# Gate and w_ukv loads of a decoder layer in 512 KB pieces, each behind a count of the products

## The chip, the cores and the metric

The kernel runs on all 8 cores of one Trainium2 chip. Each core runs the same program on its own data and no core waits for another. The time is the device time of the slowest core in microseconds (us). Each core has a matrix engine (TensorE, PE in the profile; PEld is its weight load), VectorE (DVE), ScalarE (ACT), GpSimd (POOL) and SyncE (SP), which here does nothing but issue DMA transfers from HBM to the on-chip memory. Sixteen DMA engines per core carry all transfers. The engines run side by side and meet at semaphores.

## The reference

One layer of a decoder over 512 tokens with 1024 channels, in float32. `xn` is the normed input; one projection of it gives the inputs of two token mixers and two gates:

```
h   = x + W_out( sigmoid(gA) * RWKV7(xn) + sigmoid(gB) * MLA(xn) )
out = h + PEER(RMSNorm(h))
```

RWKV7 is a recurrence with a delta rule over 8 heads of 64 channels. For each token the state S is updated as `S = S * w + (S @ -kk) (kk * a) + v k` and read with `r`. MLA is causal attention with 8 heads whose q, k and v are made from small latents by the weights `w_ukv`, `w_uq_nope` and `w_uq_pe`. The gates gA and gB are `xn` times a 1024 x 2048 matrix, `w_gate`. PEER picks 128 of 16384 single-neuron experts for each token (8 heads, 16 each) and gathers their rows of 8 KB from HBM.

## The kernel before

Core c computes the 64 tokens that end at 64 (c + 1). It does the recurrence over all the tokens before them too, in 8 chunks of 64 tokens, so each core does equal work. The trunk is one program order per engine, written out by hand; an engine waits at a semaphore until its count is reached. The stages in the order of time:

- Input projection (L451, L467), until about 105 us.
- Pair products (matmul lines L567, L576, L618, L630): the chunks' products of k, b, r and v in four groups g of eight units. Counts: `RV_done` and `KV_done` go up by one for each group, to GR = 4.
- Inversion (L587, later L567): a triangular matrix of each unit is inverted by levels, doubling the block size. Step n does `first_product(n)`, which raises `x_done`, and `second_product(n - 2)`, which raises `t_done`; there are 20 of each. A product is 32 matmuls of 64x64, so a step is mostly a pair of 64 matmuls from L587. Between them ScalarE copies the first product out of PSUM (L1092, `x_out`), VectorE adds the second one (L1378, `t_out`) and transposes it (L1145, L1146), and ScalarE moves one half home (L1027, `tt_out`). GpSimd makes the level masks (L1514, `level_ready`) in the first half of the stage. `beside_inverse(n)` puts MLA's products between the steps: `v_tile` and `k_pair` need `w_ukv`, `q_up` and `qpe_up` the two `w_uq` tensors.
- Scan (L838 and the lines after it): the eight chunks in order, with attention and the 16 `gate_piece` calls in between (L785). Piece n multiplies by half of `w_gate[f]`, f = n // 2. `sa_done` and `gate_done` go up in this stage.
- The tail of the trunk: `mla_w_o` (L869, tensors `w_b`), `rw_w_o` (`w_a`), `w_out`, and the addition of `x_own`.
- PEER: queries, top 16 by VectorE, the gathers of 64 rows for each of 128 partitions, a token and half of the heads (L1768), and the products with them (L1748, L1628).

What sets the order of the weight loads is one list in SP's program. SP issues a transfer, or stops at a wait; all that stands behind a wait waits with it. Many buffers are reused, so that most waits there are needed to keep a load from overwriting something. In the kernel before, the list from the end of the projection to the scan reads as follows: w_ukv (1 MB), gate 0 (1 MB) and x_own (256 KB) at once when the last projection tile is done; w_uq_nope after the last KV product; w_uq_pe and gate 1 after the last RV product; gate 2 when all level masks are made; gate 3 after four first products; gate 4 after the k and v products; gate 5 after qpe_up; mask and norm2 rows after 8 first products; gate 6 after 12, gate 7 after 16; the four mla_w_o tiles after all 20.

## Time and profile before

| | |
|---|---|
| Median of 3 runs | 516.41 us (515.52 to 518.52) |
| The profiled execution | 516.24 us |
| Its span on core 0, the slowest | 514.4 us (506.1 to 514.4 over the cores) |
| PE busy | 379.3 us (74%) |
| DVE busy | 307.3 us (60%) |
| ACT busy | 147.3 us (29%) |
| q0, the gathers: share of the 16 DMA engines | 38.2% |
| q1, the loads issued by SP | 25.0% |

All rows below are of this one execution, and of core 0 where no other is named; times count from its first instruction. A busy PE is not a PE at its peak, since matmuls are pipelined. The granted clock is TensorE's alone: 1.00 is 2.4 GHz and 0.50 is 1.2 GHz. In a row of the timeline the first number is the start, the second how long the group took, and the bracket at the end how long the engine was idle before it and what ended that; "issue" means that the profile shows nothing it waited for.

### The profile page before, as it was taken

What the parts mean: (1) busy time and instruction counts of PE and PEld (TensorE: products, weight loads), DVE (VectorE), ACT (ScalarE), POOL (GpSimd) and SP (SyncE); (2) the same over time, 40 slices, a digit from 0 to 9 for tenths busy, and PEclk for the clock granted to TensorE, in tenths of its full rate; (3) what the DMA queues carried; (4) which work ended last, traced back from release to release, by engine and by line L of the source; (5) the groups of instructions that cost most, each with busy time, mean ns of one, the idle gap of its engine ahead of it and who ended that gap; (6) DMA issues with size and microseconds to landing.
All of it is one profiled execution on the core that took longest, in us unless ns stands there. A gap on an engine that the chain in (4) does not pass through costs nothing. (4 is left out here: it accounts for less than half of the span.)

```text
span 514.4 us, 9191 instructions; the slowest of 8 cores (506.1 to 514.4 us)
## 1 busy us (share of the span) xinstructions
PE 379.3 (74%) x3744; PEld 173.3 (34%) x3744; DVE 307.3 (60%) x671; ACT 147.3 (29%) x319; POOL 124.6 (24%) x125
## 2 busy tenths in 40 slices
PE   1998979888799587889986885066666566666656
PEld 0555434478457366545532432011111011111111
DVE  2588859947824478466542399996454444454444
ACT  3268792434446444212120213111000000000000
POOL 3860000000592000000000027348444334340000
PEclk9998989998999855599999889569555555555566
DMA  8725233150415522422699419999999999999994
GB/s 237 233 61 187 82 124 114 51 184 5 129 50 196 177 84 84 164 92 75 238 310 326 191 26 311 326 345 343 343 341 348 318 330 347 340 348 344 338 321 176
DMA packets 20346, 111.10 MB, mean 216 GB/s; under 512 B 2480, under 2 KB 2864, under 8 KB 10064
## 3 DMA queue, kind: packets, MB, share of 16 engines
q0 software_dynamic: 9504, 67.11, 38.2%
q1 hardware_dynamic: 10384, 43.17, 25.0%
q8 instruction: 30, 0.49, 0.4%
q10 hardware_dynamic: 416, 0.23, 0.2%
q14 instruction: 12, 0.10, 0.1%
HBM read 110.24 MB, written 0.26 MB: 215 GB/s over the span
## 5 line engine op out<-in xcount | busy, mean ns | idle before, releaser
L1628 PE MATMUL ps<-arena 128*64 128x512 f32 x256 | 112.4, 979 | 81.4 <-DVE arena L1741 81.4
L1748 DVE CUSTOM_DVE_ANT_0 arena<-arena 128x1024 f32<-128x1024 f32 x64 | 78.4, 1225 | 79.7 <-DMA arena<-in_peer_uv_dram,arena 79.5
L1768 POOL DMA_INDIRECT arena<-in_peer_uv_dram,arena x62 | 71.3, 1150 | 223.4 <-DVE arena L1722 146.7
L1628 PEld LDWEIGHTS ps<-arena 128*64 128x64 f32 x256 | 20.7, 193 | 173.1 <-issue 173.1
L1667 ACT ACTIVATE arena<-arena 128x1 f32<-128x1 f32 x64 | 13.0, 203 | 162.1 <-DVE arena L1748 162.1
L451 PE MATMUL ps<-arena 128*128 128x65 f16 (+2 forms) x408 | 52.3, 289 | 5.4 <-DVE arena L1152 5.4
L1514 POOL TENSOR_TENSOR arena<-arena,consts 128x512 f32<-128x512 f32 x20 | 25.7, 1316 | 94.2 <-PE ps L495 76.1
L451 PEld LDWEIGHTS ps<-arena 128*128 128x128 f16 (+1 forms) x408 | 26.7, 101 | 33.9 <-issue 10.4
L587 PE MATMUL ps<-arena 64*64 64x64 f32 x1152 | 29.4, 267 | 11.2 <-issue 4.9
L587 PEld LDWEIGHTS ps<-arena 64*64 64x64 f32 x1152 | 26.1, 176 | 23.6 <-issue 14.7
L467 PE MATMUL ps<-arena 128*128 128x512 f32 x48 | 23.4, 645 | 10.5 <-DVE arena L1161 10.5
L1378 DVE TENSOR_TENSOR arena<-ps,arena 128x512 f32<-128x512 f32 x16 | 11.1, 692 | 28.3 <-PE ps L587 28.2
L1152 DVE SCALAR_TENSOR_TENSOR arena<-arena 128x1024 f16<-128x1024 f32 (+1 forms) x18 | 20.4, 1132 | 8.6 <-ACT arena L918 8.6
L1092 ACT ACTIVATE arena<-ps 128x512 f32<-128x512 f32 x20 | 11.9, 596 | 37.5 <-PE ps L587 33.1
L1741 DVE TENSOR_SCALAR arena<-consts,arena 128x64 f32<-128x64 f32 x64 | 19.8, 310 | 0.0
L918 ACT ACTIVATE arena<-arena 128x1024 f16<-128x1024 f32 (+1 forms) x18 | 17.5, 978 | 3.8 <-DMA arena<-in_w_in_dram 3.8
L1574 PE MATMUL ps<-arena 128*64 128x512 f32 x64 | 17.8, 707 | 0.0
L1027 ACT ACTIVATE arena<-arena 64x256 f32<-64x256 f32 x40 | 16.6, 415 | 3.9 <-DVE arena L1314 3.2
L467 PEld LDWEIGHTS ps<-arena 128*128 128x128 f32 x48 | 9.7, 207 | 21.9 <-DVE arena L1161 11.0
L785 PE MATMUL ps<-arena 128*64 128x512 f32 x64 | 16.8, 613 | 0.0
L567 PE MATMUL ps<-arena 64*64 64x64 f32 x256 | 13.0, 268 | 2.4 <-DVE arena L1425 2.3
L567 PEld LDWEIGHTS ps<-arena 64*64 64x64 f32 x256 | 11.7, 178 | 8.0 <-issue 8.0
(310 smaller groups left out, 538.4 us busy)
## 6 DMA issues: line engine op xcount, KB each, us to landing
arena<-in_w_in_dram SPq DMA_DIRECT2D x19, 512.0 KB, 4.2
arena<-in_w_gate_dram SPq DMA_DIRECT2D x8, 1024.0 KB, 8.2
arena<-in_w_q_dram SPq DMA_DIRECT2D x8, 1024.0 KB, 17.7
arena<-in_w_out_dram SPq DMA_DIRECT2D x8, 512.0 KB, 5.7
arena<-in_xT_dram SPq DMA_DIRECT2D x8, 256.0 KB, 7.1
arena<-in_mla_w_o_dram SPq DMA_DIRECT2D x4, 512.0 KB, 7.0
arena<-in_rw_w_o_dram SPq DMA_DIRECT2D x4, 512.0 KB, 4.0
arena<-in_peer_uv_dram,arena POOLq DMA_INDIRECT x66, 46.8
```

The source lines that it names most:

```text
L451: last = pe.matmul(ps[0:m, bank_of(name), 0:cols.stop - cols.start], w[:, part_of(name), f, 0:m], xs[:, f, cols], start=f == 0 and w is w_ ...
L467: last = pe.matmul(ps[:, bank_of(TILES[n])], ring[n % NRAW][:, f], xw[:, f], start=f == 0, stop=f == KT - 1)
L567: last = pe.matmul(ps[HALF[e], bank_, q * C:(q + 1) * C], stationary[HALF[e], s_at + q], moving[HALF[e], m_at + q], start=True, stop=True)
L587: last = pe.matmul(ps[out, bank_ + b, i * C:(i + 1) * C], stationary[rows, s_at + q], moving[rows, m_at + q], start=True, stop=True)
L918: act.activation(w_hi[:, part_of(name), :, 0:tile_m(name)], tile_raw(name), ACT.Copy, scale=SCALE).then_inc(w_hi_ready, 1)
L1152: dve.scalar_tensor_tensor(w_lo[:, part_of(name), :, 0:m], tile_raw(name), SCALE, w_hi[:, part_of(name), :, 0:m], ALU.mult, ALU.subtract). ...
L1514: pool.tensor_tensor(group(dst, g), group(AabT, g), level_mask(f"level{level}_t", slice(0, P), GP), ALU.mult).then_inc(level_ready, 1)
L1574: last = pe.matmul(ps[HALF[b], 1 + l % 2], hwT[:, i, HALF[b]], k.w_q[l][b][:, i], start=i == 0, stop=i == 3)
L1628: last = pe.matmul(ps[HALF[b], 5 + b], weights[:, j % 4], rows[s][:, D + b * T:D + (b + 1) * T], start=False, stop=j == PICKS - 1)
L1741: dve.tensor_scalar(weights[:, j % 4], fold, acts[:, j:j + 1], gates[:, j:j + 1], ALU.mult, ALU.mult).then_inc(weight_ready, 1)
L1748: dve.tensor_tensor_reduce(junk, rows[s][:, 0:D], xrep, 1.0, 0.0, ALU.mult, ALU.add, dots[:, j:j + 1]).then_inc(dot_done, 1)
L1768: pool.indirect_dma_start(rows[s], None, io["peer_uv"], bass.IndirectOffsetOnAxis(ap=index[:, j:j + 1], axis=0)).then_inc(row_ld[s], 16)
```

## The change

Every gate load and the w_ukv load is made in two halves of 512 KB: `gate_load` takes one side (columns 0 to 1023, or 1024 to 2047) at a time, and `paced_gate_load(f, n)` waits for `x_done` to reach n before the first side and n + 1 before the second. The second half of w_ukv and the halves of gate 0 wait for one more RV product each. The waits for x_done of the later gates are shifted by one count so that each half has its own. The x_own load moves from the start of the pair products to behind gate 6. The mla_w_o tiles wait for `sa_done` as well, two for 1 and two for 2. The readers wait for 32 in place of 16 on the gate and w_ukv semaphores, since each now has two transfers, and `q_up` waits for 32 in place of 48, since x_own is no longer ahead of it.

```diff
+            def gate_load(f, sides_=(0, 1)):
+
+                for side in sides_:
+                    cols = slice(side * D, (side + 1) * D)
+                    sp.dma_start(w_gate[f][:, cols], io["w_gate"][f][:, cols]).then_inc(gate_ld[f], 16)
+
+            def paced_gate_load(f, n):
+
+                for side in range(2):
+                    sp.wait_ge(x_done, n + side)
+                    gate_load(f, (side,))
+
             sp.wait_ge(tile_done, NT)
-            sp.dma_start(w_ukv, io["w_ukv"]).then_inc(ukv_ld, 16)
-
-            def gate_load(f):
-                sp.dma_start(w_gate[f], io["w_gate"][f]).then_inc(gate_ld[f], 16)
-
-            gate_load(0)
-            sp.dma_start(k.x_own, io["x_own"]).then_inc(up_ld, 16)
+            sp.dma_start(w_ukv[:, 0], io["w_ukv"][:, 0]).then_inc(ukv_ld, 16)
+            sp.wait_ge(RV_done, 1)
+            sp.dma_start(w_ukv[:, 1], io["w_ukv"][:, 1]).then_inc(ukv_ld, 16)
+            sp.wait_ge(RV_done, 2)
+            gate_load(0, (0,))
+            sp.wait_ge(RV_done, 3)
+            gate_load(0, (1,))
             sp.wait_ge(KV_done, GR)
             sp.dma_start(w_uqn, io["w_uq_nope"]).then_inc(up_ld, 16)
             sp.wait_ge(RV_done, GR)
+            sp.wait_ge(x_done, 1)
             sp.dma_start(w_uqp, io["w_uq_pe"]).then_inc(up_ld, 16)
-            gate_load(1)
+            paced_gate_load(1, 2)
             sp.wait_ge(level_ready, GR * len(A_level))
             sp.wait_ge(tt_out, GR)
-            gate_load(2)
-            sp.wait_ge(x_done, GR)
-            gate_load(3)
+            paced_gate_load(2, GR)
+            paced_gate_load(3, GR + 2)
             sp.wait_ge(k_done, PAIRS)
             sp.wait_ge(v_done, TT)
-            gate_load(4)
+            paced_gate_load(4, 2 * GR)
             sp.wait_ge(mla_pe, MLA_PE["qpe_up"])
-            gate_load(5)
-            sp.wait_ge(x_done, 2 * GR)
+            paced_gate_load(5, 2 * GR + 2)
+            sp.wait_ge(x_done, 3 * GR)
             sp.dma_start(mask, io["mask"]).then_inc(mask_ld, 16)
             for b in range(2):
                 sp.dma_start(k.norm2_rows[HALF[b]], io["norm2_rows"][b:b + 1].to_broadcast([C, T])).then_inc(mask_ld, 16)
-            sp.wait_ge(x_done, 3 * GR)
-            gate_load(6)
-            sp.wait_ge(x_done, 4 * GR)
-            gate_load(7)
+            paced_gate_load(6, 3 * GR + 1)
+            sp.wait_ge(x_done, 3 * GR + 3)
+            sp.dma_start(k.x_own, io["x_own"]).then_inc(up_ld, 16)
+            paced_gate_load(7, 4 * GR + 1)
             sp.wait_ge(x_done, 5 * GR)
             sp.wait_ge(tt_out, NX + GR)
             for j in range(RT):
+                if j % 2 == 0:
+                    sp.wait_ge(sa_done, j // 2 + 1)
                 sp.dma_start(w_b[j], io["mla_w_o"][j * P:(j + 1) * P, :]).then_inc(w_b_ld, 16)
```

The order of SP's queue (engine SP), at the start of the pair products, before. The names are the tensors that the transfers fill and the semaphores that SP waits for.

```order
L363 DMA arena<-in_w_ukv_dram 128x2048 [waits trunk_tile_done]
L366 DMA arena<-in_w_gate_dram 128x2048
L369 DMA arena<-in_x_own_dram 128x512
L371 DMA arena<-in_w_uq_nope_dram 128x1536 [waits trunk_KV_done]
L373 DMA arena<-in_w_uq_pe_dram 128x768 [waits trunk_RV_done]
```

The same place on SP with the change:

```order
L375 DMA arena<-in_w_ukv_dram 128x1024 [waits trunk_tile_done]
L377 DMA arena<-in_w_ukv_dram 128x1024 [waits trunk_RV_done]
L366 DMA arena<-in_w_gate_dram 128x1024 [waits trunk_RV_done] x2
L383 DMA arena<-in_w_uq_nope_dram 128x1536 [waits trunk_KV_done]
L386 DMA arena<-in_w_uq_pe_dram 128x768 [waits trunk_x_done,trunk_RV_done]
```

The three transfers that stood behind one wait are one now, and x_own is gone from here.

SP's queue in the inversion and up to the mla_w_o tiles, before:

```order
L366 DMA arena<-in_w_gate_dram 128x2048
L366 DMA arena<-in_w_gate_dram 128x2048 [waits trunk_tt_out,trunk_level_ready]
L366 DMA arena<-in_w_gate_dram 128x2048 [waits trunk_x_done]
L366 DMA arena<-in_w_gate_dram 128x2048 [waits trunk_v_done,trunk_k_done]
L366 DMA arena<-in_w_gate_dram 128x2048 [waits trunk_mla_pe]
L386 DMA arena<-in_mask_dram 128x512 [waits trunk_x_done]
L388 DMA arena<-in_norm_rows_dram 64x512 x2
L366 DMA arena<-in_w_gate_dram 128x2048 [waits trunk_x_done] x2
L396 DMA arena<-in_mla_w_o_dram 128x1024 [waits trunk_tt_out,trunk_x_done]
L396 DMA arena<-in_mla_w_o_dram 128x1024 x3
```

And with the change:

```order
L366 DMA arena<-in_w_gate_dram 128x1024 [waits trunk_x_done] x2
L366 DMA arena<-in_w_gate_dram 128x1024 [waits trunk_x_done,trunk_tt_out,trunk_level_ready]
L366 DMA arena<-in_w_gate_dram 128x1024 [waits trunk_x_done] x3
L366 DMA arena<-in_w_gate_dram 128x1024 [waits trunk_x_done,trunk_v_done,trunk_k_done]
L366 DMA arena<-in_w_gate_dram 128x1024 [waits trunk_x_done]
L366 DMA arena<-in_w_gate_dram 128x1024 [waits trunk_x_done,trunk_mla_pe]
L366 DMA arena<-in_w_gate_dram 128x1024 [waits trunk_x_done]
L398 DMA arena<-in_mask_dram 128x512 [waits trunk_x_done]
L400 DMA arena<-in_norm_rows_dram 64x512 x2
L366 DMA arena<-in_w_gate_dram 128x1024 [waits trunk_x_done] x2
L403 DMA arena<-in_x_own_dram 128x512 [waits trunk_x_done]
L366 DMA arena<-in_w_gate_dram 128x1024 [waits trunk_x_done] x2
```

Each half has a wait of its own. No instruction of the other engines moves; on TensorE only the counts that three waits ask for differ.

## Rows read from the trace of the kernel before

**Rows 1.** The page, 40 slices: granted clock, DMA engines' busy share, rate.

```profile
PEclk9998989998999855599999889569555555555566
DMA  8725233150415522422699419999999999999994
GB/s 237 233 61 187 82 124 114 51 184 5 129 50 196 177 84 84 164 92 75 238 310 326 191 26 311 326 345 343 343 341 348 318 330 347 340 348 344 338 321 176
```

**Rows 2.** Spans and clocks of the cores.

```profile
core 0: 514.4 us, clock 0.777
...
core 7: 506.1 us, clock 0.789
```

**Rows 3.** Stretches: PE, PEld, DVE, ACT, POOL busy, clock, DMA share, GB/s.

```profile
172.00:175.30 3.30, 0.53 (x18) 0.42 (x19) 2.19 (x4) 1.54 (x4) 0.00 (x0) 1.00 0.68 228
...
176.80:215.00 38.20, 33.05 (x700) 24.64 (x701) 25.20 (x40) 15.95 (x32) 0.00 (x0) 0.50 0.28 98
```

**Rows 4.** Waits of PE, 160 to 180 us, core 7: total, times, longest.

```profile
PE ps L587 <- issue: 5.7, 2, 5.4
```

**Rows 5.** Timeline of PE, 164.5 to 182 us.

```profile
168.06 0.82 PE L587 MATMUL ps<-arena 64*64 64x64 f32 x35 [0.83 <-issue]
...
169.80 1.16 PE L587 MATMUL ps<-arena 64*64 64x64 f32 x64
172.17 0.53 PE L587 MATMUL ps<-arena 64*64 64x64 f32 x18 [1.21 <-ACT arena L1092]
176.77 1.55 PE L587 MATMUL ps<-arena 64*64 64x64 f32 x46 [4.07 <-issue]
```

**Rows 6.** DMA queues: whole run, 166.8 to 174.2, 174.2 to 175.5, 106 to 215.

```profile
q8 instruction: 30, 0.49, 0.4%
...
q1 hardware_dynamic: 524, 2.34, 94.7%
...
q8 instruction: 1, 0.02, 5.5%
...
q8 instruction: 17, 0.28, 1.0%
```

**Rows 7.** SP's queue, 157 to 170 us: issue time, how long, what.

```profile
157.65 9.33 SPq L366 DMA_DIRECT2D arena<-in_w_gate_dram  x4
167.02 0.43 SPq L386 DMA_DIRECT2D arena<-in_mask_dram  x1
```

**Rows 8.** Timeline of PE, pair products, core 0 and then core 7.

```profile
112.18 0.88 PE L495 MATMUL ps<-arena,consts 128*128 128x64 f32 x6
...
122.52 1.16 PE L457 MATMUL ps<-consts,small 128*128 128x128 f32 x8 [0.51 <-DVE arena L1309]
...
110.55 0.88 PE L495 MATMUL ps<-arena,consts 128*128 128x64 f32 x6
...
119.03 1.16 PE L457 MATMUL ps<-consts,small 128*128 128x128 f32 x8 [0.16 <-DVE arena L1309]
```

**Rows 9.** Timeline of PE and DVE later in the inversion.

```profile
179.79 1.73 DVE L1345 RECIPROCAL arena<-arena 128x128 f32<-128x128 f32 x2
...
185.35 1.75 DVE L1352 RECIPROCAL arena<-arena 128x256 f32<-128x256 f32 x1 [0.56 <-ACT arena L1082]
...
193.02 0.69 DVE L1378 TENSOR_TENSOR arena<-ps,arena 128x512 f32<-128x512 f32 x1 [0.72 <-PE ps L587]
193.74 0.45 DVE L1145 STREAM_TRANSPOSE arena<-arena 128x256 f32<-128x256 f32 x1
...
193.82 1.99 PE L587 MATMUL ps<-arena 64*64 64x64 f32 x64 [0.86 <-DVE arena L1378]
```

**Rows 10.** Stretch of core 2 ahead of its stall, columns as rows 3.

```profile
169.80:173.20 3.40, 1.91 (x86) 1.45 (x83) 2.28 (x6) 3.28 (x9) 0.00 (x0) 1.00 0.98 374
```

**Rows 11.** The scan's L838 on cores 0 and 7: durations, first and last start.

```profile
L838 PE MATMUL ps<-arena x128: 218/218/365, 215.0 to 259.8; 64*64 64x64 f32 x128
...
L838 PE MATMUL ps<-arena x128: 218/218/268, 208.8 to 254.2; 64*64 64x64 f32 x128
```

More of the change, by code:

```diff
@@ L666, in q_up @@
                 pe.wait_ge(v_out, TT)
-                pe.wait_ge(up_ld, 48)
+                pe.wait_ge(up_ld, 32)
                 for i in range(PAIRS):
@@ L703, in v_tile @@
                 if t == 0:
-                    pe.wait_ge(ukv_ld, 16)
+                    pe.wait_ge(ukv_ld, 32)
                     pe.wait_ge(mla_dve, MLA_DVE["kvd1"])
@@ L776, in gate_piece @@
                 f, side = divmod(n, 2)
-                pe.wait_ge(gate_ld[f], 16)
+                pe.wait_ge(gate_ld[f], 32)
                 if n == 0:
```

## The prediction

> **What bounds the kernel now.** The page comes first: the granted clock drops to half in slices 15 to 17 (180 to 219 us), behind two slices in which the DMA engines are busy in bursts (digit 5), and from slice 25 on those engines stand at 9 [rows 1]. The late part is bound by its gathers, and nothing here touches them; the dip in the middle is the question. The eight cores differ by 8 us, core 0 is the slowest, core 7 one of the fastest [rows 2]. Then the stretches: from 176.8 to 215.0 us, the second part of the inversion, TensorE ran at 0.50, so at 1.2 GHz, and was busy 33.05 of 38.20 us, VectorE 25.20 [rows 3].
>
> Why did the clock fall? Of the waits of PE between 160 and 180 us, one has no other engine as its cause: L587 waits for "issue", on core 7 for 5.7 us, 5.4 of them at once [rows 4]. The timeline of core 0 puts it inside one product of 64 matmuls: 18 go out at 172.17, the other 46 at 176.77, after 4.07 us; a smaller wait of 0.83 us lies likewise inside a product at 168.06 [rows 5]. No semaphore stands between two matmuls of one product, so PE lacks not data but instructions. The DMA view agrees: queue q8, of the kind "instruction", carries 30 packets with 0.49 MB in the whole run. PE has 3744 matmuls and as many weight loads, 7488 / 30 = 250 to a packet, so q8 is PE's. From 166.8 to 174.2 us q8 moved nothing, and q1, the weights, filled 94.7% of the engines; between 174.2 and 175.5 one q8 packet moves, and PE goes on at 176.77 [rows 5, 6]. SP had queued four gate loads of 1 MB from 157.65 on (the four ended by the end of that row's 9.33 us) and the mask and norm2 rows right behind at 167 [rows 7]. The clock was 1.00 from 172.0 to 175.3, with only 18 matmuls in it, and 0.50 from 176.8 on [rows 3].
>
> The Trainium skill ("Runtime: NRT & Kernel Launch", Instruction fetch mechanics) says that an engine refills 256 instructions at a time while it runs the current block, and that the cost is mostly hidden; the packets of this trace agree with the block, and the 4.07 us do not agree with "hidden".
>
> **The change part by part.** Nine transfers of 1 MB (w_ukv, eight gates) become 18 of 512 KB, and all but the first wait for a count of the products; x_own moves from 106 us to behind gate 6. The order pieces show both stretches.
>
> Pair products. Core 0's first PE packet of this stage comes late too. From the start of L495 to the start of L457, the same work, core 0 takes 112.18 to 122.52 = 10.34 us and core 7 takes 110.55 to 119.03 = 8.48 [rows 8]. At 106 us 2.25 MB are queued now, 0.5 MB with the change. Bounds 0 and 1.9; I take 1.5, close to core 7's row, since nearly the whole clump is gone.
>
> The small stall of the inversion: bounds 0 and 0.8, I take 0.8. The large one, 4.07 us: at this place the queue will hold halves of gates 4 and 5, one to a product. A half takes 0.52 MB at the page's best 348 GB/s, 1.5 us [rows 1], an estimate from that slice's rate. A packet behind one half is late by at most that, so 2.6 to 4.1 come back; I take 4.1, because VectorE gives these products slack, as the next paragraph shows.
>
> The clock. At 1.2 GHz the 64 matmuls of a product pair take 1.99 us and wait 0.86 for VectorE's addition, a pitch of 2.85 [rows 9]. At 2.4 GHz they take 1.16 [rows 5], so a plain pitch would be 2.02. Halving PE's whole 33.05 us would free 16.5, but VectorE works in order beside it, and its 25.20 us stay. Where reciprocals stand behind the addition (1.73 us at 179.79, 1.75 at 185.35 [rows 9]) VectorE is the longer one; in the plain products the hand-off from PE costs it some 0.5 us (2.02 less the 1.5 us of an addition of 0.69 and two transposes of up to 0.45 [rows 9]), some nine times. 25.2 + 4.3 = 29.5 in place of 38.2: at most 8.7 us, with the clock up all the way. Will it stay up? Ahead of its own stall core 2 held 1.00 over 3.4 us with 86 matmuls [rows 10], which is the pace of plain products. But where VectorE bounds, PE will idle 2 to 3 us at a time, and a fall there costs the rest, since the same products never brought the clock back between 176.8 and 215.0. Bounds 0 and 8.7; I take the middle, 4.3.
>
> What is hidden. Of the gate weights, gate 0 is read first, in the scan, and gate 7 last; the last half is issued two products before the inversion ends, a whole scan ahead of its use. The mla_w_o rows, held now for sa_done 1 and 2, leave one or two of the scan's eight chunks later than today and are read behind the last one, after 259.8 [rows 11]. x_own is read in the last addition of the trunk. The second half of w_ukv waits for the first RV product and is read after the fourth. Behind SP's new waits stand only other loads, none of them needed sooner; nine more issues cost an engine that waits anyway. All of these are 0, and each would be one piece of 1.5 us if its cover were gone.
>
> Downstream. Core 7 starts the scan at 208.8 and core 0 at 215.0, and their spans are 506.1 and 514.4 [rows 2, 11]: what is won ahead of the scan is carried to the end. I count it once.
>
> Sum: 1.5 + 0.8 + 4.1 + 4.3 = 10.7 us. The profiled execution took 516.24 us (span 514.4, and 1.84 around it), as good as the median of the three runs, 516.41. 516.4 - 10.7 = 505.7.
>
> **The rivals.**
> - The clock is kept up to the scan (0.20). For it: core 2's row. Against: VectorE's long pieces. 1.5 + 0.8 + 4.1 + 8.7 = 15.1, so 501.3.
> - The stall goes and the clock falls all the same at product 10 or 11, where the sums for k and q hang on each other (0.18). 1.5 + 0.8 + 4.1 = 6.4, so 510.0.
> - The pieces free nothing (0.09). At 157.6 us, when the level masks are ready, the counts for gates 2 and 3 are met already, and up to 2 MB go in one burst as before. Or the weights were never in the packet's way: had the engines alternated between q8 and q1, it would have come at once, the stall would have another cause, and smaller loads would change nothing. Against both: the long stall came behind the later clump, and q8's 7.4 us of silence end where q1 runs dry [rows 6]. 516.4.
> - Slower (0.07): a packet behind every piece. From 106 to 215 us q8 has 17 packets [rows 6]; today most of them meet an empty queue, since the loads are clumped. Then a piece of 1.5 us is under way in nearly every product. If eight packets come late by a whole piece and nothing hides it, that is 12 us against the 4.9 of stall removed: 516.4 + 7.1 = 523.5. It decides from the fourth or fifth such packet on. Against it: VectorE's slack, and only two stalls in the whole 16 us in which q1 was full.
>
> The Trainium skill ("DMA: Bandwidth & Descriptors", Queues, rings and completion order) states that each DMA engine goes round robin between its queue rows, packet by packet. By that the third rival's second form would hold and the time be 516.4; the trace does not agree, as q8 was silent beside a full q1.
>
> **How the numbers follow.** The forecast, a clock that falls part of the way, has 0.46 and a range of its own of 503 to 508.5. With the two cases beside it, 501.3 and 510.0, it holds 0.84; the bounds of their terms widen this to 499.5 and 512, and what lies beyond is left to the other 0.16. A change of this kernel can be told from none at about 0.5%, 2.6 us. The three cases are all faster by more: 0.84; same 0.09; slower 0.07.
>
> **What would show it.** Right: L587's waits for "issue" inside a product gone; 64 matmuls in 1.16 us in some products beyond the tenth, whose number times 0.83 us is the clock's share as long as VectorE allows it; the scan's first L838 near 204 us, and from there to the end 299 us as before (514.4 - 215.0). Wrong: a wait of over 2 us inside any product; a clock of 0.50 from 175 us on with no such wait ahead of it; L838 early and the end not.

## The result, and the profile after

The changed kernel takes 513.87 us, median of 9 runs (512.83 to 533.08), against 516.41 before; the ratio is 0.9942, 95% interval 0.9926 to 0.9959. That is 3.0 us less, where the prediction had 10.7 and a range that ended at 512.0. One of the nine runs, the one of 533.08, had the cores of one die at a lower clock and is left out of the ratio. Faster, but the forecast was wrong in size.

The page of the profiled execution (514.8 us, span 512.9), whose rows answer to [rows 1], and the line of the inversion's products:

```profile
PEclk9998989988999755699999887669655555555556
DMA  8734233113426543152799419999999999999994
...
L601 PE MATMUL ps<-arena 64*64 64x64 f32 x1152 | 29.4, 267 | 11.3 <-issue 4.9
```

The dip of the clock in slices 14 to 17 is still there, and TensorE (PE) still stands 4.9 us for "issue" in L601, which was L587. The spans of the slowest and the fastest core, beside [rows 2]:

```profile
core 2: 512.9 us, clock 0.773
...
core 7: 502.5 us, clock 0.813
```

Core 7 did nearly all that was forecast, and its clock was the highest of all. Core 2 did not. TensorE's timeline of core 2 at the place of [rows 5] (start, duration, then idle time and what ended it):

```profile
165.21 0.68 PE L601 MATMUL ps<-arena 64*64 64x64 f32 x29
168.10 0.82 PE L601 MATMUL ps<-arena 64*64 64x64 f32 x35 [2.20 <-issue]
...
172.21 0.53 PE L601 MATMUL ps<-arena 64*64 64x64 f32 x18 [1.21 <-ACT arena L1106]
175.44 1.55 PE L601 MATMUL ps<-arena 64*64 64x64 f32 x46 [2.69 <-issue]
```

The stall of step 10 (behind 18 of 64 matmuls) is 2.69 us where [rows 5] have 4.07, and the small one of step 8 (behind 29) is 2.20 where they have 0.83. [rows 5] are of core 0; core 2 itself had 3.79 and 1.65 before. In the mean of the cores the large one fell from 4.4 to 1.2 us, and the small one rose from 0.8 to 1.5, to 3.02 on core 6. SP's timeline of core 2 says why (start, time from first to last issue, count):

```profile
156.32 2.21 SPq L366 DMA_DIRECT2D arena<-in_w_gate_dram  x4
```

Four halves go out within 2.2 us. At that moment the level masks are ready, and the counts of 4 to 7 first products that gates 2 and 3 wait for have been met for some time. The pieces are small, but they leave together: one clump of 2 MB, and the packet of step 8 moves only at 165.3 us. The DMA view of core 2 from 157 to 165.2 us, and then to 167.2 us (packets, MB, share of the 16 engines):

```profile
q1 hardware_dynamic: 483, 1.79, 83.2%
...
q1 hardware_dynamic: 176, 0.65, 91.7%
q8 instruction: 1, 0.02, 5.3%
```

Not a q8 packet in 8 us, as in [rows 6], now earlier. But when it moves, q1 is still at 91.7%: the packet does not wait until q1 is empty. The trace of the kernel before had shown that already, at its small stall, where core 0's q8 packet passes from 165.6 to 166.8 us in the middle of the full stretch:

```profile
q1 hardware_dynamic: 70, 0.47, 94.8%
q8 instruction: 1, 0.02, 4.9%
```

On core 7 the same two waits were 0.53 and 1.32 us, and its clock held. First its stretch from 173 us until the clock fell, then core 4's, whose waits were only 1.10 and 1.05 us (columns as [rows 3]: PE, PEld, DVE, ACT, POOL, clock, DMA, GB/s):

```profile
173.00:191.30 18.30, 12.26 (x444) 8.48 (x436) 17.71 (x30) 10.44 (x22) 0.00 (x0) 1.00 0.50 150
```

```profile
172.00:206.10 34.10, 28.64 (x635) 21.37 (x635) 25.52 (x40) 14.57 (x31) 0.00 (x0) 0.50 0.36 109
```

So the clock can fall without a long wait for instructions. And it can hold while VectorE is the longer one: in core 7's stretch VectorE was busy 17.71 of 18.30 us, TensorE 12.26. The scan's L852 (L838 before, [rows 11]) on cores 7 and 2:

```profile
L852 PE MATMUL ps<-arena x128: 218/218/267, 203.0 to 248.5; 64*64 64x64 f32 x128
```

```profile
L852 PE MATMUL ps<-arena x128: 218/218/365, 213.6 to 258.5; 64*64 64x64 f32 x128
```

From there to the end it is 299.5 us on core 7 and 299.3 on core 2, as before.

### The profile page after: what moved, and what is told of

Its sections match the earlier page's. It is cut to its first block and busy times, and to the rows that moved or that the text cites. A ratio compares the mean times of both kernels' runs of the same rounds, so it can differ in the third digit from the quotient of the medians.

```text
span 512.9 us, 9202 instructions; the slowest of 8 cores (502.5 to 512.9 us)
## 1 busy us (share of the span) xinstructions
PE 381.2 (74%) x3744; PEld 173.9 (34%) x3744; DVE 307.5 (60%) x671; ACT 147.1 (29%) x319; POOL 122.0 (24%) x125
## 5 line engine op out<-in xcount | busy, mean ns | idle before, releaser
L1782 POOL DMA_INDIRECT arena<-in_peer_uv_dram,arena x62 | 68.8, 1109 | 225.0 <-DVE arena L1736 146.4
L601 PE MATMUL ps<-arena 64*64 64x64 f32 x1152 | 29.4, 267 | 11.3 <-issue 4.9
L601 PEld LDWEIGHTS ps<-arena 64*64 64x64 f32 x1152 | 26.1, 176 | 23.6 <-issue 14.7
L1392 DVE TENSOR_TENSOR arena<-ps,arena 128x512 f32<-128x512 f32 x16 | 11.1, 692 | 28.3 <-PE ps L601 28.2
L1588 PE MATMUL ps<-arena 128*64 128x512 f32 x64 | 17.8, 707 | 0.0
## 6 DMA issues: line engine op xcount, KB each, us to landing
arena<-in_w_in_dram SPq DMA_DIRECT2D x19, 512.0 KB, 3.5
arena<-in_w_gate_dram SPq DMA_DIRECT2D x16, 512.0 KB, 4.8
arena<-in_w_out_dram SPq DMA_DIRECT2D x8, 512.0 KB, 5.3
arena<-in_mla_w_o_dram SPq DMA_DIRECT2D x4, 512.0 KB
arena<-in_rw_w_o_dram SPq DMA_DIRECT2D x4, 512.0 KB
```

What stands on the lines that cost most here:

```text
L601: last = pe.matmul(ps[out, bank_ + b, i * C:(i + 1) * C], stationary[rows, s_at + q], moving[rows, m_at + q], start=True, stop=True)
L1588: last = pe.matmul(ps[HALF[b], 1 + l % 2], hwT[:, i, HALF[b]], k.w_q[l][b][:, i], start=i == 0, stop=i == 3)
L1782: pool.indirect_dma_start(rows[s], None, io["peer_uv"], bass.IndirectOffsetOnAxis(ap=index[:, j:j + 1], axis=0)).then_inc(row_ld[s], 16)
```

## The experiments

All the traces together first. "Waits" is the time that TensorE waits for issue in the inversion's products from 160 to 180 us. The two stretches are from the first matmul of step 8 to that of step 12, and from there to the scan. All three are means over the 8 cores of one profiled execution, worked out from the waits and the starts of the products. Ratios are to runs of the kernel before on the same chip, since the times differ between chips and sessions (from the scan to the end the means of the cores are 298 to 304 us).

| kernel | ratio, 95% interval | waits | steps 8 to 12 | step 12 to scan |
|---|---|---|---|---|
| before | 1 | 5.2 | 17.8 | 29.5 |
| before, second trace | | 4.7 | 17.4 | 29.9 |
| changed | 0.9942 (0.9926 to 0.9959) | 2.7 | 14.5 | 29.5 |
| changed again | 0.9957 (0.9929 to 0.9985) | 2.7 | 14.7 | 30.5 |
| pair products only | 0.9989 (0.9966 to 1.0012) | 5.3 | 18.2 | 30.0 |
| inversion only | 0.9909 (0.9881 to 0.9938) | 2.4 | 14.4 | 29.7 |
| no loads in the inversion | 0.9823 (0.9788 to 0.9857) | 0 | 9.9 | 30.9 |
| spread | 0.9865 (0.9841 to 0.9888) | 0.6 | 11.1 | 30.4 |
| quiet | 0.9910 (0.9874 to 0.9946) | 2.0 | 13.0 | 30.6 |
| quiet, filled | 0.9979 (0.9952 to 1.0005) | 2.0 | 13.5 | 36.5 |
| spread, late | 0.9862 (0.9831 to 0.9894) | 0.5 | 11.0 | 30.0 |
| the same, whole loads | 0.9854 (0.9821 to 0.9888) | 0.0 | 9.9 | 31.1 |
| clump made bigger | 0.9943 (0.9918 to 0.9968) | 3.7 | 16.0 | 30.0 |
| spread, late, light fillers | 0.9825 (0.9792 to 0.9857) | 0.3 | 13.3 | 27.6 |
| whole loads, better fillers | 0.9755 (0.9708 to 0.9801) | 0 | 9.9 | 28.9 |
| changed, with fillers | 0.9853 (0.9814 to 0.9892) | 3.3 | 15.1 | 27.2 |

Theory A: a PE instruction packet waits behind the weights that are queued when it is due, and the clump at 157 us is what is left of that. The rivals are named with each run.

### No loads in the inversion

```diff
-            paced_gate_load(2, GR)
...
-            paced_gate_load(7, 4 * GR + 1)
             sp.wait_ge(x_done, 5 * GR)
+            (mask, norm2 rows, gates 2 to 7, x_own)
```

> The changed kernel, but nothing is issued between gate 1 and the end of the inversion: gates 2 to 7, mask, norm2 rows and x_own all follow behind the 20th first product (the loads are complete, only late, so the scan may wait for gates). It asks what the inversion is worth with an empty load queue. Theory A (a PE instruction packet waits behind whatever weights are queued): no wait for issue over 1 us inside a product of L601 between 157 us and the scan, on any core. On the clock the theories part. Theory B (the clock falls because TensorE stood still for a packet): it stays at 1.00 through the plain products to about 190 us on every core, and from the first L601 to the first L838/L852 it takes about 68 us, as on core 7 of the changed kernel (68.4). Theory C (the clock falls by the stage's own pattern of small products and hand-offs, packets or not): it falls between 168 and 178 us on most cores as before, and the inversion takes 72 to 74 us against 75.1 in the mean of the cores with the change and 78.4 before. The end: 6.5 MB then stand ahead of the scan's gate pieces, 19 us at 348 GB/s, so the whole time says little: 510 to 525.

No core waited for issue. The waits of core 1 from 160 to 180 us (total, times, longest):

```profile
PE ps L595 <- ACT arena L1100: 2.1, 2, 1.2
PE ps L595 <- DVE arena L1386: 1.9, 3, 0.8
```

Steps 8 to 12 took 9.9 or 10.0 us on every core: 7.9 less than before, 4.6 less than with the change. Of the 7.9 us, 5.2 are the waits; the other 2.7 fit products that ran at 2.4 GHz. Theory A holds here. On the clock neither B nor C was right. It stayed up to 176 us on three cores and to between 180 and 184 on five, then fell on all, without a packet in the way; core 4's two stretches:

```profile
172.00:184.00 12.00, 7.20 (x207) 4.61 (x203) 10.89 (x18) 6.26 (x14) 0.00 (x0) 0.90 0.01 3
184.00:206.00 22.00, 18.58 (x412) 14.54 (x414) 14.38 (x23) 9.90 (x20) 0.00 (x0) 0.50 0.09 21
```

VectorE is busy 10.89 us of the first 12.00, TensorE 7.20. So VectorE bounds there and TensorE idles ahead of the fall. That the idling makes the clock fall is theory C' from here on; this run does not show it by itself. The inversion took 69.1 to 72.8 us. That the whole kernel is 1.8% faster though 6.5 MB come late says that the scan does not need its gates early.

### Gates 3 and 4 ahead of gate 2 (spread)

```diff
+            paced_gate_load(3, GR)
+            sp.wait_ge(k_done, PAIRS)
+            sp.wait_ge(v_done, TT)
+            paced_gate_load(4, GR + 2)
             sp.wait_ge(level_ready, GR * len(A_level))
             sp.wait_ge(tt_out, GR)
-            paced_gate_load(2, GR)
-            paced_gate_load(3, GR + 2)
-            sp.wait_ge(k_done, PAIRS)
-            sp.wait_ge(v_done, TT)
-            paced_gate_load(4, 2 * GR)
+            paced_gate_load(2, 2 * GR)
```

> The changed kernel with gate 3 (behind 4 first products) and gate 4 (behind k and v products, 6 first products) moved ahead of gate 2, whose buffer is free only when the level masks are ready at 157 us. The clump of four halves issued within 2 us at 156 to 158 us, and the fifth at 162, are gone. Theory A with the clump as cause of the new stall at the 29th matmul of the step at 165 us: that wait (0.4 to 2.2 us, mean over the cores about 1.2 us) falls under 0.5, inversion 73.5 to 74 us in the mean of the cores, time 511.5 to 512.7, ratio to before 0.990 to 0.993. Rival (any one half in the way is enough, clump or not): the waits stay as large in sum, only at other indices, 513.9, ratio 0.995. If the clock also stays up because no wait over 1 us comes before 171 us (theory B): 507 to 509.

The wait at step 8 is gone on all cores, and three of eight kept one at step 10, the longest on core 6:

```profile
169.88 0.53 PE L601 MATMUL ps<-arena 64*64 64x64 f32 x18 [1.21 <-ACT arena L1106]
173.10 1.55 PE L601 MATMUL ps<-arena 64*64 64x64 f32 x46 [2.69 <-issue]
```

The ratio, 0.9865, is better than any figure given but the one with a kept clock, and the clock was not kept: it fell between 172 and 183 us. Order alone, with the same pieces, is worth at least as much as the change itself (0.8% on top of its 0.6%). Core 6 shows that order is not all: SP issued halves at 162.0 and 166.1 us there, one at a time, and step 10 still waited 2.69 us.

### The two halves of the change

```diff
 pair products only: from gate 1 on
-            paced_gate_load(1, 2)
+            whole_gate_load(1)
 ...
 inversion only: at the end of the projection
-            sp.dma_start(w_ukv[:, 0], io["w_ukv"][:, 0]).then_inc(ukv_ld, 16)
-            sp.wait_ge(RV_done, 1)
 ...
+            sp.dma_start(w_ukv, io["w_ukv"]).then_inc(ukv_ld, 16)
+            sp.dma_start(w_gate[0], io["w_gate"][0]).then_inc(gate_ld[0], 16)
+            sp.dma_start(k.x_own, io["x_own"]).then_inc(up_ld, 16)
```

> Only the part of the change in the pair products: w_ukv and gate 0 in halves behind RV products, x_own out of the way (behind gate 6); from gate 1 on whole loads as in the kernel before. The two traces had the first product of the inversion at 133.9 us in the mean of the cores before and 134.1 after, with 0.8 us less at the first fetch (index of about 1536 instructions) and 0.8 us more near the second half of gate 0. Theory D (the saving is taken back by a packet that meets the later half of gate 0): time as before, 516.0 to 516.8, ratio 1.000, first L587 at 134 us in the mean. Prediction's term of 1.5 us: 514.9, ratio 0.997.

> Only the part of the change in the inversion and the mla_w_o waits: w_ukv, gate 0 and x_own whole at the end of the projection as before, from gate 1 on halves behind first products. Theory D: all of the gain is here, 513.5 to 514.3, ratio 0.995. If the pair products gave 1.5 us of it: 515.4, ratio 0.998.

The pair products alone give 0.9989, not told from 1, and its interval holds both forecasts, 0.997 and 1.000. The inversion alone gives 0.9909, better than both of its forecasts and more than the whole change gave on either chip, though the intervals overlap. In the traces the pair products (from the 1409th to the 2600th instruction of TensorE) take 24.6 us in the mean with the old loads (before, its second trace and inversion only: 24.5, 24.4, 24.6) and 23.9 with the halves (the changed kernel, its second trace and pair products only). So 0.6 us. The old clump costs where it meets a packet, here on core 3 of the inversion-only run, and on 4 of its 8 cores:

```profile
114.97 0.49 PE L584 MATMUL ps<-arena 64*64 64x64 f32 x8 [0.81 <-ACT arena L1029]
117.37 1.77 PE L584 MATMUL ps<-arena 64*64 64x64 f32 x56 [1.91 <-issue]
```

The other cores lose nothing there. With the halves a packet is late further on instead, at 127 to 129 us, by 0.45 to 1.54 us on five cores of the changed kernel; that gate 0's later halves, issued at 120 to 127 us, are in its way is likely, not shown.

### Quiet from 158 to 171 us

```diff
             sp.wait_ge(level_ready, GR * len(A_level))
             sp.wait_ge(tt_out, GR)
-            paced_gate_load(2, 2 * GR)
+            gate_load(2)
             sp.wait_ge(mla_pe, MLA_PE["qpe_up"])
-            paced_gate_load(5, 2 * GR + 2)
+            paced_gate_load(5, 2 * GR + 3)
```

> The changed kernel with its pieces put where TensorE asks for no instructions: gate 3 behind 4 and 5 first products, gate 4 behind 6 and 7, gate 2 with the level masks at 157 us, then nothing until the 11th first product (171 us), gates 5, 6, 7, mask and x_own one by one from there. With an empty queue (nothing issued in the inversion) the packets came at 159.4, 165.1 and 169.7 us. Theory A: no wait for issue over 1 us inside a product of L601 on any core; the stretch from step 8 to step 10 as in the run without loads, inversion shorter by 6 us than the kernel before (mean over the cores), time 0.985 to 0.988 of before, level with or 1 us under the version that only moved gates 3 and 4 (0.9865). Rival (that version's remaining waits, on 3 cores of 8, do not come from pieces at 162 to 168 us): the same waits on as many cores, 0.9865. The clock falls on all cores between 175 and 184 us either way, by theory C' (VectorE bounds the stage there and TensorE idles).

The expectation fell. Both halves of gate 2 now go with the second half of gate 4, three within 1.5 us, and the wait at step 8 is back: 3.02 us on core 4, whose SP and PE rows are

```profile
158.71 1.46 SPq L366 DMA_DIRECT2D arena<-in_w_gate_dram  x3
...
170.11 0.82 PE L601 MATMUL ps<-arena 64*64 64x64 f32 x35 [3.02 <-issue]
```

In the spread version the same core issued two there (158.22, x2) and had no wait at step 8. The wait at step 10, which the rival gave to chance, fell under 1 us on all cores. Half a megabyte more or less ahead of a packet decides here: behind 1.5 MB step 8 waited 0.3 to 3.0 us over the cores, behind 1 MB not at all.

### Both lessons, and the same with whole loads

```diff
             paced_gate_load(2, 2 * GR)
             sp.wait_ge(mla_pe, MLA_PE["qpe_up"])
-            paced_gate_load(5, 2 * GR + 2)
-            sp.wait_ge(x_done, 3 * GR)
+            paced_gate_load(5, 2 * GR + 3)
+            sp.wait_ge(x_done, 3 * GR + 1)
 ...
 whole loads: each pair of halves, gates 2 to 7
-            paced_gate_load(3, GR)
+            sp.wait_ge(x_done, GR)
+            whole_gate_load(3)
```

> The version that moved gates 3 and 4 ahead of gate 2 (gate 2 again in two steps, behind the level masks and behind the 8th first product), and on top gate 5 one first product later (11 and 12 in place of 10 and 11), mask at 13, gate 6 at 14 and 15, x_own at 16. It puts together what the two runs before showed: two halves at 157 us leave the packet of step 8 in time, three do not, and a half at 165 to 167 us met the packet of step 10 on 3 cores of 8. Theory A: no wait for issue over 1 us in L601 on at least 7 cores; inversion 6.2 to 6.6 us shorter than before in the mean, time 0.984 to 0.987 of before. Rival (the remaining waits come by chance, wherever a piece stands): 1 to 2 us of waits per core in the mean, 0.989 to 0.992.

> The places without the pieces: gates 2 to 7 as whole loads of 1 MB, each issued where its first half is issued in the spread version (gate 3 behind 4 first products, gate 4 behind 6, gate 2 behind 8 and the masks, 5 behind 11, 6 behind 14, 7 behind 17). It asks whether the size of a piece or its place counts. Theory A' (what counts is how many bytes are still queued when a packet is due, so place first): waits for issue at step 8 of 0 to 1.5 us, since 1 MB at 157 to 158 us takes 3 us, none at step 10; 0.986 to 0.990. Rival (small pieces let the packet through, big ones do not): waits of 1.5 to 3 us at each of steps 8 and 10, 0.994 to 1.000.

0.9862 and 0.9854: no difference by size is measured, with intervals of 0.3% to either side. That was asked in the new order only. In the changed kernel the halves of gates 4 and 5 also got later counts than the whole loads had, and no run tells the halving from the later counts there. With whole loads one core of eight waited for issue, 0.2 us; with halves two did, 0.8 and 3.0. Core 1 with whole loads, gate 2 on SP at 158.67 and TensorE through steps 9 and 10 unbroken:

```profile
158.67 0.33 SPq L369 DMA_DIRECT2D arena<-in_w_gate_dram  x1
...
168.46 1.16 PE L610 MATMUL ps<-arena 64*64 64x64 f32 x64
170.84 1.16 PE L610 MATMUL ps<-arena 64*64 64x64 f32 x64 [1.22 <-ACT arena L1115]
```

### A bigger clump

```diff
             sp.wait_ge(tt_out, GR)
+            sp.wait_ge(gate_ld[1], 32)
+            sp.dma_start(w_gate[1], io["w_gate"][1]).then_inc(gate_ld[1], 16)
             paced_gate_load(2, GR)
```

> The changed kernel with its clump made bigger: gate 1 is loaded a second time (1 MB, same bytes to the same place) when the level masks are ready, ahead of the halves of gates 2 and 3. Theory A (the packet of step 8 comes when the queue runs dry): 1 MB more is 3 us more, so the wait at the 29th matmul of step 8 grows by 2.5 to 3 us on every core, to 3 to 5.5 us; time 2 to 3 us above the changed kernel, 1.000 to 1.002 of before. Rival (the packet takes turns with the weights and its lateness has another cause): the wait stays at 0.4 to 3.2 us, mean 1.5, 0.996.

This was a miss for the theory in its first form. The wait at step 8 was to grow to 3 to 5.5 us; it was 0 to 2.75 us, 1.1 in the mean of the cores against 1.5 in the changed kernel. That is the figure that the rival gave, and so is the time, nearly (0.9943 where it had 0.996). All that grew is the wait of step 10, from 1.2 to 2.6 us. Core 1:

```profile
169.06 0.82 PE L603 MATMUL ps<-arena 64*64 64x64 f32 x35 [2.75 <-issue]
...
176.12 1.55 PE L603 MATMUL ps<-arena 64*64 64x64 f32 x46 [2.42 <-issue]
```

And its DMA queues from 166.6 to 174.5 us:

```profile
q1 hardware_dynamic: 728, 2.65, 94.7%
q8 instruction: 2, 0.03, 1.4%
```

Two q8 packets pass here while q1 fills 94.7% of the engines. So a packet does not wait until q1 runs dry, as the prediction read [rows 6]. It comes late, but comes through a queue to which SP goes on adding. That fits a packet that waits behind what was queued when it was asked for, not behind what is added later. The moment of the asking is not in the trace, so this stays an inference. What the runs without loads and with other orders do show is that the loads are the cause of the lateness.

### Fillers: what the clock is worth

```diff
+            def filler(n):
+                cols = T // 2 if n in (11, 12, 15, 16) else T // 4
+                if n == 12:
+                    pe.wait_ge(mla_act, MLA_ACT["qpe_sd"])
+                pe.matmul(ps[:, 4 if n < 12 else 5, 0:cols], ident, w_gate[0][:, 0:cols], start=True, stop=True)
             for n in range(NX + GR + LAG):
 ...
+                if n >= 11:
+                    filler(n)
                 beside_inverse(n)
```

That is the last form. The first, on the quiet version, had 64 columns between the two products of a step and 512 behind them, from step 12 on; the second, on the spread and late one, had this form's widths, but all in PSUM bank 5, behind a wait for `qpe_sd` in step 11.

> The same loads, and from step 12 of the inversion on TensorE gets filler products whose result nobody reads (128x64 between the first and the second product of a step, 128x512 behind the second), so that it stands still less while VectorE works. It asks whether the idle time makes the clock fall and what a kept clock is worth. Theory C' (idle behind VectorE makes it fall): clock 1.00 from 175 us to the scan on most cores; the stretch of steps 12 to 20 (15.1 us on nearly all cores now) takes 12.5 to 14 us and the last one 9.6 in place of 11.6 to 12.5; 3 to 4.5 us less than without the fillers, 0.978 to 0.981 of before. Rival D (the clock has another cause, or VectorE is the bound at either clock): clock as before or up without a gain; the fillers then cost 0 to 3 us, since at 1.2 GHz a 128x512 takes about 1 us against 0.86 us of idle: 0.986 to 0.992.

> The same loads as the version beside it, and fillers of 128x128 (128x256 in steps 11, 12, 15, 16) behind the second product of each step from 11 on, narrow enough to fit in the 0.86 us that TensorE waits for VectorE at 2.4 GHz. Theory C' (TensorE's idle time behind VectorE makes the clock fall, and VectorE leaves room): the clock stays at 1.00 up to the scan or is back by 190 us on most cores, the stage from step 12 on takes 2 to 5 us less than in the version beside it (12.2 in place of 15.1 was seen on one core that held its clock), 0.977 to 0.982. Rival D (the fillers cost what the clock gives): within 1 us of the version beside it. Rival E (too little work to hold the clock): the clock falls as without them and each filler costs up to 0.3 us at 1.2 GHz, 1 to 3 us more.

The wide ones cost more than they gave: 0.9979 against 0.9910 without, worse than either forecast. On core 1 each filler of 512 columns (two instructions in the trace, x2) took 2.07 us at 1.2 GHz and 1.12 at 2.4, twice the estimate of the expectation for 1.2 GHz:

```profile
184.79 2.07 PE L782 MATMUL ps<-arena,consts 128*128 128x512 f32 x2
...
200.27 1.12 PE L782 MATMUL ps<-arena,consts 128*128 128x512 f32 x2
```

But the clock came back at 184 to 197 us, in the quiet version without fillers at 207 to 214. The light ones gave 0.9825 against 0.9862, just short of the forecast of theory C', and the intervals overlap. From step 12 to the scan they saved 2.4 us, and steps 8 to 12 took 2.3 us more. One wait shows why:

```profile
175.88 0.79 PE L782 MATMUL ps<-arena,consts 128*128 128x256 f32 x2 [2.69 <-ACT arena L1106]
```

The first filler itself waited for ScalarE, and the clock fell at 170 to 178 us on all cores. Two more kernels take the two effects apart:

> Whole gate loads in the spread places and the light fillers, the first of them into another PSUM bank so that it does not wait for ScalarE (that wait was 2.7 us in step 11 of the run with light fillers, and the clock fell behind it for 3 to 17 us on every core). Theory C' (idle TensorE is what makes the clock fall): without that wait the clock stays at 1.00 from 118 us to the scan on at least 4 of 8 cores, steps 12 to the scan 2 to 3 us shorter than with the light fillers before, 0.977 to 0.980 of before. Rival (the clock falls there anyway, the wait was no cause): falls on all cores at 174 to 178 us as before, 0.981 to 0.985.

> The changed kernel, loads as they are, with the same fillers: the clock's share alone. Most cores then still have waits of 0.5 to 3 us for packets at steps 8 and 10, ahead of the first filler, and the clock falls there. Theory C': fillers bring it back by 190 us in place of 206 to 212, and the way from step 12 to the scan is 3 to 5 us shorter than in the changed kernel: 0.985 to 0.988 of before. Rival D (the clock is worth nothing there, VectorE bounds): 0.994 to 0.998.

Without that wait 0.9755, the best kernel of this study, 2.4% under the one before and a little better than theory C' had said. But its forecast of the clock missed: the clock was up until 180 us on every core, then low for one or two stretches of 3 to 10 us, so it held to the scan on none. And steps 12 to the scan took 28.9 us, not 2 to 3 less than the 27.6 of the light fillers. From 176 to 206 us, core 5 here, and core 5 of the changed kernel with fillers:

```profile
176.00:206.00 30.00, 25.04 (x627) 17.91 (x626) 25.23 (x41) 14.16 (x29) 0.00 (x0) 0.94 0.33 109
```

```profile
176.00:206.00 30.00, 24.52 (x691) 17.76 (x690) 26.54 (x44) 14.74 (x30) 0.00 (x0) 1.00 0.37 109
```

Over the 8 cores that stretch has a mean clock of 0.58 in the changed kernel and 0.92 with fillers, its waits for packets (3.3 us) left as they are. With whole loads the same two means are 0.59 without fillers and 0.90 with them. Step 12 to the scan takes 27.2 us in place of 29.5 and 30.5, and the ratio is 0.9853 against 0.9942 and 0.9957. The 0.9% to 1.0% are 4.6 to 5.4 us. The trace shows 2.3 to 3.3 of them behind step 12, less 0.4 to 0.6 that steps 8 to 12 took longer; where the rest comes from is open (the intervals leave some 2 us).

The table's waits end at 180 us, and that hides something. A TensorE whose clock is up comes to the next packet sooner. From 180 to 215 us the two kernels with the last fillers wait for packets again, 1.6 and 1.4 us in the mean of the cores, where the changed kernel waits 0.2 and the one before 0. Here is core 1 with whole loads, behind one load of 1 MB that SP issued at 179.8 us:

```profile
184.52 1.15 PE L610 MATMUL ps<-arena 64*64 64x64 f32 x60 [0.44 <-DVE arena L1411]
187.50 0.33 PE L610 MATMUL ps<-arena 64*64 64x64 f32 x4 [1.83 <-issue]
```

So 1 MB is not always little enough, and the fillers' gain is what is left after these waits.

The Trainium skill ("TensorE: Matmul & The Clock Gate", A second HAM failure mode: psum-queue depth-cycling) describes a kernel whose TensorE idled for moments between groups of matmuls and whose clock fell and rose with it. The runs here agree: with no packet wait at all the clock fell behind 12 us in which TensorE was busy 7.20, and with whole loads the mean clock from 176 to 206 us went from 0.59 to 0.90 once the idle time was filled. Core 7 of the changed kernel, which held its clock for 18 us unfilled, shows that idle time alone does not settle when it falls.

### Before and changed once more

> The kernel before once more, for a second trace: how much the stage lengths and the first fetch of the pair products differ between two executions of one kernel. Expected: a wait for issue of 4 to 5.7 us at the 18th matmul of step 10 on every core again; the pair products 24.5 us in the mean of the cores, plus or minus 0.5; spans of the cores in another order.

> The changed kernel itself once more, on the chip of these runs, as the common ground for them, and for a second trace: 0.994 of before; on most cores two waits for issue of 0.5 to 3 us at steps 8 and 10, the clock down from 168 to 178 us on.

No edit. The second trace of before has a wait of 3.2 to 4.6 us at step 10 on every core and one of 1.4 to 1.7 at step 8 on four; the changed kernel repeats 2.7 us of waits. The expected range at step 10, 4 to 5.7 us, was too high by up to 0.8; the pair products, 24.4 us, came as expected. Which core is the slowest changes from run to run (0 in the first trace of before, 3 in the second).

## Why the prediction was wrong

Point by point, by its own terms.

- **What bounds it: right.** The two waits of L587 are waits for instruction packets behind the gate loads: with no loads they are gone on all cores, and the stage is 7.9 us shorter from step 8 to 12.
- **The large stall, 4.1: mis-sized.** In the mean of the cores it fell from 4.4 to 1.2 us, so 3.2 came back. Step 10 kept a wait of up to 2.69 us. "At this place the queue will hold halves of gates 4 and 5, one to a product" came true: on core 2 the halves of gates 2 and 3 had landed by 168.9 us, and single halves followed, issued at 162.1, 168.5 and 170.6. What failed is the bound that a packet behind them is late by 1.5 us at most; why it can be more is not shown.
- **The small stall, 0.8: wrong in sign.** It grew from 0.8 to 1.5 us in the mean, to 3.02 on core 6. Together the two gave 2.5 us (5.2 to 2.7) of 4.9. This is the first step that failed: the prediction took a wait of its own for each half as spacing in time. The order pieces show the wait for `level_ready` ahead of gate 2, and the third rival says that "the counts for gates 2 and 3 are met already, and up to 2 MB go in one burst as before". It had 0.09, and its time was given as no change at all; it was the mechanism, at half strength.
- **The clock, 4.3: the largest miss, 0.8 measured.** From step 12 to the scan the mean is 29.5 us before and after. The rest of the 3.3 us between steps 8 and 12, 0.8 us, fits products that ran at 2.4 GHz ahead of a later fall. This is the second step that failed: the middle between 0 and 8.7 was taken for want of a row that could decide it. The second rival (0.18), in which the clock falls all the same, came true on seven of eight cores. The cause is shown in part only. The clock fell there at 168 to 174 us, behind waits for packets and for ScalarE, and with no packet late it fell at 176 to 184 all the same; which wait did it on which core is not told apart. With the clumps gone too, in the spread versions, the ratios of 0.985 to 0.987 are about 509 us on the prediction's scale, and that rival had 510.0. On core 7 the clock held to 191 us and the scan began at 203.0, which is what the sum had said (near 204). The bound of 8.7 is not refuted: without the waits, steps 8 to 12 took 12.6 us before and 9.9 with no loads, and from step 12 to the scan 29.5 before and 24.8 on the fastest core with fillers, together up to 7.4 us less.
- **Pair products, 1.5: 0.6.** The prediction took the whole 1.9 us between cores 0 and 7 [rows 8] for a late packet. Only 0.71 of it is a wait for issue; in the rest core 0 does the same products more slowly, and its clock rose at 120.7 us, core 7's at 115.4:

```profile
115.07 1.77 PE L576 MATMUL ps<-arena 64*64 64x64 f32 x56 [0.71 <-issue]
```

  Over the cores that wait was 0.7 to 2.0 us on five of eight, and with the halves another one came in its place.
- **Downstream: right to within 1 us.** From the scan to the end the cores take 298.1 us in the mean before and 299.0 after. 2.5 + 0.8 + 0.6 = 3.9 us by the traces, 3.0 measured.
- **Hidden work: right.** Nothing that was held back was missed: the scan waits for no gate, even with 6.5 MB issued behind the inversion.
- **Slower, a packet behind every piece: not seen.** q8 met pieces, and single ones cost something now and then (2.69 us on core 6 of the spread version, 2.97 on core 2 of the late one), but on one to three cores of eight and never at every piece.

The check "a wait of over 2 us inside any product" came true (core 2), and so did "a clock of 0.50 from 175 us on with no such wait ahead" (core 4, whose waits were 1.10 and 1.05).

The rows for the burst were there. SP is freed at 157.6 us [rows 7] and 2 MB take 6 us at the page's 348 GB/s [rows 1], to about 163.6. With an empty queue the packet that step 8 needs moved at 159 to 163 us, so it falls into that burst as it had fallen into the clump before.

## What to carry to other kernels

Pacing by counts spaces loads only while no other wait stands in the list; behind a late wait (here the level masks) the counts are met and the pieces leave in one clump. So put in front of the late wait what does not need it, and keep the half dozen us ahead of a dense stretch of instructions free of more than a load of 1 MB. In the new order the size of a piece made no difference that these runs can measure; its place was worth 4 us. And where one engine bounds and TensorE idles in short waits, narrow filler products were worth 1% here. None of them should wait for anything (one that waited 2.69 us took the gain with it), and each should fit the gap at either clock: 128 columns, 0.79 us at 1.2 GHz beside gaps of 0.86 in the plain steps, won; 512 columns, 2.07 us, lost.

## What the runs showed of the hardware

- A PE instruction packet can come late behind weights. With nothing queued no core waited. Behind 1 MB issued some 7 us ahead, step 8 did not wait (four kernels, all cores; 0.28 us on one core of a fifth), behind 1.5 MB it waited 0.3 to 3.0 us, behind 2 MB 0.2 to 4.9. Behind the four loads of the kernel before, step 10 waited 3.2 to 5.4 us. The packet passes while q1 is at 92 to 95%. The Trainium skill ("DMA: Bandwidth & Descriptors", Queues, rings and completion order) says that the engines go round robin between queue rows, packet by packet, and the prediction took from it that an instruction packet would be through at once. The wait of 2.75 us beside a full q1 does not agree with that, and the packets that pass there do not agree with "only when dry" either. The measurements stand between.
- From 160 to 180 us TensorE runs dry at two instructions only, the same ones on every core and in every kernel without fillers: behind matmul 29 of step 8 and behind 18 of step 10. In the kernel before, 255 instructions of TensorE lie between the two, close to the prediction's 250 to a packet.
- The clock came back under the wide fillers after 10 to 24 us and under the narrow ones after 3 to 17, where in the kernel before it stayed at 0.50 for 34 to 41 us.
